# A hybrid decoder layer on eight cores: rotary temporaries moved, first loads and the first group's units reordered

**Trace summary.** The page is one execution under the profiler, slowest core; times in us unless marked ns, Lnnn a source line. Parts: engine busy times, 40 slices in busy tenths (PEclk is TensorE's granted clock), DMA queues, the critical chain, the costliest instruction groups (busy, mean ns, idle before and its releaser), DMA issues.

```text
span 773.5 us, 16397 instructions; the slowest of 8 cores (763.6 to 773.5 us)
## 1 busy us (share of the span) xinstructions
PE 701.1 (91%) x6336; PEld 550.9 (71%) x6336; DVE 421.6 (55%) x666; ACT 275.3 (36%) x419; POOL 187.4 (24%) x152
## 2 busy tenths in 40 slices
PE   1643789999999999999999999999999999999993
PEld 0522678788888888876987758777687676886961
DVE  6522646767676767655453455454554436554454
ACT  3230344444444434235232542225523244233221
POOL 4040111112112111120151331503315034151421
PEclk9975999999999999999999999999999999999997
DMA  8999642324832223199984013121130120301214
GB/s 215 191 228 170 144 118 76 111 77 104 203 110 76 84 76 97 50 181 178 170 171 94 15 41 123 42 89 35 42 124 15 40 84 15 114 25 44 81 42 136
DMA packets 33102, 77.94 MB, mean 101 GB/s; under 512 B 4593, under 2 KB 7153, under 8 KB 33026
## 3 DMA queue, kind: packets, MB, share of 16 engines
q1 hardware_dynamic: 22050, 55.37, 23.8%
q0 software_dynamic: 10976, 21.53, 17.7%
HBM read 71.41 MB, written 17.56 MB: 115 GB/s over the span
## 4 chain that ended last, share of the span: by engine, by line
PE 81%; DMA 7%; DVE 4%; issue 3%; ACT 2%; SPq 1%; POOL 1%; DVEq 0%; POOLq 0%; ACTq 0%
PE bigB L262 28%; PE bigA L262 26%; PE bigA L272 7%; PE bigB L272 6%; DMA tabs<-ys 2%; DMA ws<-w_units 2%; PE ps L313 2%; PE pk L325 2%; DVE r L618 1%; PE tp L336 1%; DMA r<-r 1%; DMA ro<-ro 1%; PE bigA L378 1%; PE ps L467 1%; PE tp L490 1%
## 5 line engine op out<-in xcount | busy, mean ns | idle before, releaser
L262 PE MATMUL bigA<-hR,ws 128*128 128x256 bf16 x1504 | 178.5, 279 | 10.1 <-DMA ws<-w_units 10.1
L262 PE MATMUL bigB<-hR,ws 128*128 128x256 bf16 x1568 | 182.0, 275 | 0.0
L262 PEld LDWEIGHTS bigA<-hR,ws 128*128 128x128 bf16 x1504 | 148.6, 100 | 33.1 <-issue 12.5
L262 PEld LDWEIGHTS bigB<-hR,ws 128*128 128x128 bf16 x1568 | 152.7, 99 | 22.3 <-issue 3.4
L1027 ACT ACTIVATE ra<-ps 128x1024 bf16<-128x1024 f32 x60 | 61.3, 1021 | 99.9 <-PE ps L313 99.9
L1246 POOL TENSOR_TENSOR ra<-r 128x1024 bf16<-128x1024 f32 x16 | 38.0, 2374 | 159.5 <-DMA r<-r 159.5
L262 PE MATMUL bigB<-GR,ws 128*128 128x256 bf16 x544 | 62.1, 272 | 1.4 <-DVE GR L799 1.0
L262 PEld LDWEIGHTS bigB<-GR,ws 128*128 128x128 bf16 x544 | 52.7, 98 | 9.5 <-issue 3.5
L698 DVE TENSOR_TENSOR ra<-ra,maskF 128x1024 bf16<-128x1024 bf16 x60 | 48.9, 815 | 14.2 <-ACT ra L1027 13.9
L262 PE MATMUL bigA<-GR,ws 128*128 128x256 bf16 x480 | 54.9, 273 | 1.3 <-DVE GR L810 0.8
L262 PEld LDWEIGHTS bigA<-GR,ws 128*128 128x128 bf16 x480 | 46.4, 98 | 8.2 <-issue 3.0
(11 more groups left out here) (165 smaller groups left out, 999.9 us busy)
## 6 DMA issues: line engine op xcount, KB each, us to landing
ws<-w_units POOLq DMA_DIRECT2D x18, 1024.0 KB, 17.1
x<-x SPq DMA_DIRECT2D x27, 512.0 KB, 4.1
r<-r SPq DMA_DIRECT2D x64, 128.0 KB, 2.3
out<-x SPq DMA_DIRECT2D x15, 512.0 KB, 4.7
hscr<-hR SPq DMA_DIRECT2D x8, 512.0 KB, 3.5
yscr<-ys SPq DMA_DIRECT2D x16, 256.0 KB, 2.2
hR<-hscr SPq DMA_DIRECT2D x8, 512.0 KB, 4.1
ys<-yscr SPq DMA_DIRECT2D x16, 256.0 KB, 2.6
```

What stands on the lines that cost most here:

```text
L262: m = e.matmul(p[:, c * 256:(c + 1) * 256], lhsT=w[:, k, c * 128:(c + 1) * 128], rhs=src[:, k, :], start=(k == 0), stop=(k == 7))
```

**Timings so far.**

| | before |
|---|---|
| median of 3 runs | 773.89 us (772.2 to 774.73) |
| profiled execution | 775.05 us, span of its slowest core 773.5 us |
| spans of the cores | 763.6 to 773.5 us |
| busy on the slowest core | PE 701.1, DVE 421.6, ACT 275.3, POOL 187.4 us |
| HBM read, written | 71.41 MB, 17.56 MB |
| the chain that ended last | PE 81%, DMA 7%, DVE 4%, issue 3%, ACT 2% |

**Task.**

```python
h = rms_norm(x, norm_w)
a_q, a_k, a_v, a_gate, b_q, b_k, b_v, b_gate, b_low, m_a, m_b = split(h @ w_in)
q, k = rope(a_q, positions), rope(a_k, positions)
# mixer A: causal window of 128, 16 heads of 64 on 2 KV heads, a sink logit in the softmax
y_a = (sliding_window_attention(q, k, a_v, a_sinks) * silu(a_gate)) @ w_a_proj
# mixer B: gated linear attention in chunks, 4 heads, decay from b_low
log_a = log_sigmoid(b_low @ b_gate_up + b_gate_bias) / 16
o_b = rms_norm(gated_linear_attention(b_q, b_k, b_v, log_a), b_out_norm_w)
y_b = (o_b * silu(b_gate)) @ w_b_proj
merged = sigmoid(m_a) * y_a + sigmoid(m_b) * y_b
out = rms_norm(x + merged @ w_out, final_norm_w)
# x: 8 x 2048 x 1024 float32; x[b] belongs to core b
```

**Change tried.** The tables' temporaries and the positions move from TM, YS and GR into ws4, and the sixth temporary is new. The waits of `silu_a` and `y_a` for the tables' store (`dtab`) go; GpSimd waits for it ahead of the load of `vb` into ws4. Group 0 runs its units in the order Q2, KV1, GA0, Q3, MA0, GA1, MA1, with explicit claims of their banks; block 3 is normalised and transposed ahead of the attention. SyncE's first loads, its table loads and two small late loads change their places, as do GpSimd's weight loads. At the end `c_fin(13)` goes behind `y_b(14)`. Lines that only follow from this are cut.

```diff
     o = [("Q", 0), ("KV", 0), ("Q", 1)]
     for g in range(NG):
         last = g == NG - 1
+        if g == 0:
+            o += [("Q", 2), ("KV", 1), ("GA", 0), ("Q", 3), ("MA", 0), ("GA", 1), ("MA", 1)]
+            continue
         o.append(("GA", 2 * g))
         if last:
...
-        gf = GR[:].rearrange("p a c t -> p (a c t)").bitcast(F32)
-        pos_in = [TM[0][:].bitcast(F32), TM[1][:].bitcast(F32)]
-        ysf = [YS[i][:].rearrange("p c t -> p (c t)").bitcast(F32) for i in range(2)]
-        tt = [ysf[0], ysf[1], gf[:, 0:512], gf[:, 512:1024], gf[:, 1024:1536]]
+        setup = WS[4][:].rearrange("p u k c -> p (u k c)").bitcast(F32)
+        pos_in = [setup[:, 0:512], setup[:, 512:1024]]
+        tt = [setup[:, 512 * i:512 * i + 512] for i in range(2, 8)]
...
-                if i < 2 or (i < FIRST_EXPLICIT and (u[0] in ("GA", "MA") or (u[0] == "Q" and u[1] > 1) or
+                if i < 2 or (PLACE[("GA", 2)] <= i < FIRST_EXPLICIT and (u[0] in ("GA", "MA") or (u[0] == "Q" and u[1] > 1) or
...
             KV(0)
             hT(2)
             Q(1)
+            hT(3)
             scores(0)
             for g in range(NG):
                 last = g == NG - 1
@@ -508,41 +511,55 @@
                     if sl == 0:
                         if g > 0:
                             oT(g - 1, 3)
-                        GA(2 * g)
+                            GA(2 * g)
+                        else:
+                            Q(2)
                         if last:
                             GK(0)
                     elif sl == 1:
-                        if 2 * g + 3 < NBLK:
+                        if 0 < g < NG - 1:
                             hT(2 * g + 3)
                         if g > 0:
                             YA(2 * g - 2)
+                        else:
+                            KV(1)
                         if last:
                             GK(1)
                     elif sl == 2:
                         oT(g, 0)
-                        MA(2 * g)
+                        if g > 0:
+                            MA(2 * g)
+                        else:
+                            GA(0)
                     elif sl == 3:
                         if last:
                             V(0)
+                        elif g > 0:
+                            Q(2 * g + 2)
                         else:
-                            Q(2 * g + 2)
+                            Q(3)
                     elif sl == 4:
                         oT(g, 1)
-                        GA(2 * g + 1)
-                        if not last:
+                        if g > 0:
+                            GA(2 * g + 1)
+                        else:
+                            MA(0)
+                        if 0 < g < NG - 1:
                             KV(g + 1)
                     elif sl == 5:
                         if 2 * g + 4 < NBLK:
                             hT(2 * g + 4)
                         if g > 0:
                             YA(2 * g - 1)
+                        else:
+                            GA(1)
                         if last:
                             V(1)
                     elif sl == 6:
                         oT(g, 2)
                         if last:
                             MA(2 * g + 1)
-                        else:
+                        elif g > 0:
                             Q(2 * g + 3)
...
-                e.tensor_scalar(out=gf[:, 512:1536], in0=gf[:, 512:1536], scalar1=-PI_LO, scalar2=PI_LO,
+                e.tensor_scalar(out=setup[:, 2560:3584], in0=setup[:, 2560:3584], scalar1=-PI_LO, scalar2=PI_LO,
...
-                if i == 0:
-                    e.wait_ge(s["dtab"], 48)
...
-                elif i == 0:
-                    e.wait_ge(s["dtab"], 48)
...
             h(2)
             rope_q(0)
             kv(0)
+            var(3)
+            h(3)
             angles_b(1)
-            var(3)
             rope_q(1)
             e.wait_ge(s["g_set"], 2)
...
                     elif sl == 1:
-                        silu_a(2 * g)
+                        if g > 0:
+                            silu_a(2 * g)
+                        else:
+                            rope_q(2)
                     elif sl == 2:
                         if g > 0:
                             y_a(2 * g - 2)
+                        else:
+                            kv(1)
+                    elif sl == 3:
+                        if g == 0:
+                            silu_a(0)
                     elif sl == 4:
-                        if not last:
+                        if 0 < g < NG - 1:
                             rope_q(2 * g + 2)
                     elif sl == 5:
-                        silu_a(2 * g + 1)
-                        if not last:
+                        if g > 0:
+                            silu_a(2 * g + 1)
+                        else:
+                            rope_q(3)
+                        if 0 < g < NG - 1:
                             kv(g + 1)
                     elif sl == 6:
                         if g > 0:
                             y_a(2 * g - 1)
+                        else:
+                            silu_a(1)
                     elif sl == 7:
                         if last:
                             scan(0, 3)
-                        else:
+                        elif g > 0:
                             rope_q(2 * g + 3)
                     norm(k)
 
                     if sl == 0 and g > 0:
                         oT(g - 1, 3)
-                    elif sl in (2, 4, 6):
+                    elif sl in (2, 4, 6) and k != 2:
                         oT(g, sl // 2 - 1)
+                    elif k == 3:
+                        oT(0, 0)
                     if k < 63:
                         mask(k + 1)
-                    if sl == 0 and 2 * g + 3 < NBLK:
+                    if sl == 0 and 0 < g < NG - 1:
                         h(2 * g + 3)
...
                     c_fin(n0 - 2)
                     c_var(n0 - 1)
+                if g and nxt:
                     c_fin(n0 - 1)
                 if nxt:
                     qe(g + 1)
                     ke(g + 1)
             m = NG - 1
             y_b(2 * m)
+            c_fin(2 * m - 1)
             y_b(2 * m + 1)
...
             sq(3)
             hT(2)
+            hT(3)
             e.wait_ge(s["v_tab"], 22)
             e.activation(out=tt[1], in_=tt[3], func=AF.Sin)
             e.activation(out=tt[0], in_=tt[3], func=AF.Sin, scale=-1.0)
-            e.activation(out=tt[2], in_=tt[4], func=AF.Sin).then_inc(s["a_tab"], 1)
+            e.activation(out=tt[5], in_=tt[4], func=AF.Sin).then_inc(s["a_tab"], 1)
...
                     if sl == 0:
-                        tanh_ga(2 * g)
+                        if g > 0:
+                            tanh_ga(2 * g)
...
                     elif sl == 2:
-                        tanh_ma(2 * g)
+                        if g > 0:
+                            tanh_ma(2 * g)
+                        else:
+                            tanh_ga(0)
...
-                        tanh_ga(2 * g + 1)
+                        if g > 0:
+                            tanh_ga(2 * g + 1)
+                        else:
+                            tanh_ma(0)
...
+                        if g == 0:
+                            tanh_ga(1)
...
             wload("q", 1)
             wload("ga", 0)
+            rs(2)
+            wload("ma", 0)
+            rot_q(0)
+            rs(3)
+            rot_k(0)
             wload("ga", 1)
-            rs(2)
-            rot_q(0)
-            rot_k(0)
-            rs(3)
-            wload("ma", 0)
             rot_q(1)
             wload("ma", 1)
             wload("wa", 0)
@@ -1319,6 +1360,7 @@
             for g in range(NG):
                 last = g == NG - 1
                 if g == 3:
+                    e.wait_ge(s["dtab"], 48)
                     wload("vb", 0)
                     wload("vb", 1)
...
             x_load(0)
+            e.dma_start(out=normw, in_=norm_w).then_inc(s["dnw"], 16)
+            x_load(1)
             e.dma_start(out=cst_sb[:], in_=cst).then_inc(s["dconst"], 16)
             e.dma_start(out=pos_in[0].bitcast(I32), in_=pos[0]).then_inc(s["dpos0"], 16)
-            e.dma_start(out=normw, in_=norm_w).then_inc(s["dnw"], 16)
-            x_load(1)
+            x_load(2)
             e.dma_start(out=pos_in[1].bitcast(I32), in_=pos[1]).then_inc(s["dpos1"], 16)
-            x_load(2)
             x_load(3)
-            e.dma_start(out=gup_sb[:], in_=gup).then_inc(s["dgup"], 16)
-            x_load(4)
             swap_q(0)
             swap_k(0)
+            x_load(4)
             swap_q(1)
             x_load(5)
             h_store(0)
             e.wait_ge(s["a_tab"], 3)
-            for i, k in enumerate((2, 1, 0)):
+            for i, k in enumerate((5, 1, 0)):
                 e.dma_start(out=tabs[i], in_=tt[k]).then_inc(s["dtab"], 16)
```

(16 more changed lines are left out.)

**After the run.** Run time went down by 1.0%.

The changed kernel takes 765.84 us (764.77 to 766.89, 4 runs) against 774.0 us of the old one: ratio 0.990, 95% interval 0.987 to 0.993. It became faster by 8.2 us, where 20 us were forecast.

What follows compares the result with a forecast made beforehand. The prediction took the start to bound the kernel, where TensorE waits for masks and normalised blocks. From 773.9 us it took 19 us for the first group and 1 us at the end: 754 us, between 745 and 763.

Steps and rivals of the forecast that it cites:

- the wait for the tables' store: Kernel start, VectorE: the 17.46 us stall ahead of the first gate product leaves the path through the moved temporaries.
- The new chain over block 3: First group: the block waits, through its reciprocal root on GpSimd, for the first rotation; first PV at about 55 us.
- swaps stretched by the weights: First group's rotation chain: swaps of 15 us and late MA1 weights end it at 108 us, kernel 777 us; slower: 0.03.
- The end of the group: First group: GA1 near 76 us, GA1 and MA1 about 5 us each, end at about 86 us, 19 us earlier.
- The tail: Kernel end: block 13's final product moved behind the YB product lets the latter start about 1.2 us sooner.

**Why the prediction was wrong.**

The direction was right, the size was not: 754 us (745 to 763) was forecast, 765.84 us measured. Two steps failed: what takes the wait for the tables' store away, and how the first group of units ends. (Q2, GA1, MA1 and the like are dense units of 32 matmuls; group 1 is the second group of tokens, and the change acts ahead of it.)

**What made the kernel faster.** The new order of units together with the new order of loads, above all the table loads that no longer stand ahead of the swap of Q2. With these table loads alone put back ahead of the swap, group 1 (its first matmul, median of the cores) started at 103.4 us in place of 93.5 us and the kernel took 1.004 of the old time in place of 0.990; with all loads in the old order 1.010; with the new loads alone, on the old units, 1.000; with the move of the temporaries alone 0.996. The forecast priced the wait and the units and left the order of the loads out of the sum.

**The wait for the tables' store, the term that carried the forecast.** VectorE stood 17.46 us ahead of the first gate product until the rotary tables were stored, and the forecast took this as removed by the new place of the temporaries. The wait went, but not through the move: with temporaries and waits put back, group 1 started at 93.4 us, as with the move (93.5 us), because in the new order of units the first gate product comes at 67.7 us, when the store, issued from 52 us on, has landed (its parts took 7.5 to 10.3 us on core 1). The move alone, in the old order, brought MA0 forward by about 8 us, and group 1 by 0.4 us at the median: MA0 then waited 2.97 us for its weights on core 5, and the next swap (the exchange of rows by DMA that rotary needs) took 11.81 us. The latest core of the one run and of the other lie further apart, 98.7 us in place of 105.6 us.

**The new chain over block 3.** The forecast put the first PV (softmax weights times values) at about 55 us, as block 3 (the fourth of 16 blocks of 128 tokens) waits for its reciprocal root, which GpSimd computes behind the first rotation; it came at 51.4 us. This step was right in kind. From there to GA1 it reckoned 21 us, with a swap of about 8 us, and it took 27.6 us: the last part of Q2's swap alone took 9.98 us. That GA1 was only 3 us late was luck, one miss against another. Nor does the chain over block 3 by itself set the end of the group: with the block's reciprocal root taken ahead of the rotation, Q2 ran about 8 us sooner and group 1 no sooner, because the slowest part of Q2's swap then took 18 to 20 us. With the weight loads cut to a quarter of their bytes it took 6.5 to 10 us in the same order of issue, and the same moved line gave 5.4 us. So in the changed kernel this chain and the transfers bind at nearly the same time; the forecast had named swaps stretched by the weights, but only as the way to a slower kernel. The Trainium skill says in "DMA: Bandwidth & Descriptors", section "Issuing engines are not separate DMA queues", that transfers of all issuing engines run on the same 16 DMA engines and interleave; the trace agrees: the slowest part of a swap from SyncE's queue took 18 to 20 us beside full loads from GpSimd's and 6.5 to 10 us beside light ones.

**The end of the group, the term that was mis-sized.** The forecast let GA1 start near 76 us and MA1 follow it directly, to end at 86 us. GA1 started at 79.0 us and ended at 82.7 us, but MA1 ran from 88.4 to 93.2 us. The 5.7 us between them were not in the sum: group 0 has seven units for eight slots, and in the empty one TensorE stands 3.9 us until ScalarE and VectorE have done GA1's gate and the next mask. With MA1 moved into that hole, a wait of 4.18 us appeared one slot later and group 1 started only 0.9 us sooner, so it is the chain of gate, mask and PV that costs here, and not the empty slot alone. So the group ended 7.2 us later than forecast, 11.7 us sooner than before instead of 19. These 7.2 us, 1.0 us of the tail below, 1.3 us behind group 1 (669.2 us in place of 667.9) and 2.2 us by which the two profiled executions lie apart from the medians (the old kernel's 1.15 us above the 773.9 us of the forecast, the changed one's 1.07 us below its own) make up 11.7 of the 11.8 us between forecast and measurement.

**The tail.** The product of block 13 behind YB was priced at 1 us; it gave nothing, 8.56 us from YB to the output unit against 8.48 us. VectorE's YB product did come 0.7 us sooner, counted from YB, but block 13's product now runs beside GpSimd's merge (timelines of the old kernel, core 5, and of the changed one, core 1):

```profile
752.99 2.12 POOL L1276 TENSOR_TENSOR wkv<-cs,ys 128x1024 bf16<-128x1024 f32 x1 [2.85 <-DVE cs L819]
...
741.58 1.28 DVE L883 SCALAR_TENSOR_TENSOR x<-x,small,fnw_bc 128x1024 f32<-128x1024 f32 x1
...
741.93 2.91 POOL L1317 TENSOR_TENSOR wkv<-cs,ys 128x1024 bf16<-128x1024 f32 x1 [2.15 <-DVE cs L832]
```

The merge took 2.91 us; it had taken 2.12 us. The output unit waits for it, and began 0.25 us behind its end in both kernels; the product of YB(15) that the profile names as its releaser ended at about the same time.

**What stays open.** The new order of units with neither the move nor the new loads was not run. How much of the 3.3 us between the table loads alone and all loads in the old order belongs to which load was not taken apart. With the temporaries and their waits put back the kernel took 0.994 (0.991 to 0.996) of the old time, against 0.990 (0.987 to 0.993): that the move is worth a few tenths of a per cent of the time is not ruled out, though group 1 started alike. In the changed kernel, too, Q2's swap leaves within 2 us behind two weight loads; why it takes half as long there (9 to 11 us) as it does 7 us earlier is not shown.

**What to carry to other kernels.**

A wait that is taken off one engine is worth only what the next chain beside it leaves: here a chain over one block and the traffic of weight loads ended within a few microseconds of each other. The first shortened alone gave nothing, the second alone 2.7 us, both together 8.0 us of group 1's start. A small transfer on which work hangs belongs in front of loads that nobody waits for yet, in its queue's order and in time: look at what stands ahead of it on the issuing engine, above all a wait (here 9.9 us). When units are reordered, count the slots: one without a dense unit shows the whole attention chain, though filling it gave only 0.9 us here.

**What the hardware showed unasked.**

VectorE's mask of 128x1024, 0.69 us as a rule, took 2.07 us, 2.35 us and 2.75 us where it ran beside GpSimd's rotation of 2.3 us, and GpSimd's merge grew from 2.12 to 2.91 us beside a product on VectorE. The Trainium skill says in "SBUF — State Buffer", section "Who interferes with whom", that a VectorE instruction with two SBUF inputs contends with a GpSimd instruction that reads SBUF; the trace agrees with these numbers.

TensorE's granted clock fell behind the long holes: it was 0.58 in the stretch from 40 to 60 us of the changed kernel, in which TensorE worked 9.9 of 20 us, and Q2 took 5.8 us; MA1, behind the hole at 83 us, took 4.8 us, where GA1 before it took 3.65 us. From 50 to 55 us it was 0.50, the level of 1.2 GHz, and from 60 to 80 us 1.00, that of 2.4 GHz. So a hole cost more than its length: about 1.2 us more in MA1.
